# Four waits moved to their readers, six weight blocks asked for singly, a sum placed behind a product

### What is the reference?

```python
shift1, scale1, gate1, shift2, scale2, gate2 = _modulation(cond, p['w_ada'], p['b_ada'])
h = _rmsnorm(x, p['norm1_g']) * (1.0 + scale1) + shift1
proj = h @ p['w_in']                      # y_rg | x_rg | u | v, 1024 each
...
xc = _centred_dwconv(x_rg, p['conv_w'], p['conv_b'])
hf, hf_last = _rglru_dir(xc, h0[:, 0], ..., False)   # gates, then a scan
hb, hb_last = _rglru_dir(xc, h0[:, 1], ..., True)
rg_out = jax.nn.gelu(y_rg) * (hf + hb)
ch_out = _chunk_sgu(uv[..., :D_CH], uv[..., D_CH:], p['sgu_w'], p['sgu_b'], n_chunks)
mix = jnp.concatenate([rg_out, ch_out], axis=-1) @ p['w_out']
x = x + gate1 * mix
h2 = _rmsnorm(x, p['norm2_g']) * (1.0 + scale2) + shift2
ff = jnp.square(jax.nn.relu(h2 @ p['w_ff1'])) @ p['w_ff2']
x = x + gate2 * ff
...
y = _rmsnorm(x, final_g)
```

### What does the change do?

In the opening, the `x` products that become possible with a modulation block are issued one block later. The gate weights `gao` and `gio` are loaded after the last opening block instead of after the third. In the output projection's first channel tile of each token group, the wait for the last `cho` tiles stands before the ninth matmul and names the tiles that are read. ScalarE waits for the cleared pads before the first exponential of a head's gates instead of before the tanhs, and for the sum of head 6 instead of head 7 before `u` of head 1. The last six blocks are waited for one at a time, and the sum over the first tile's squares is a product later.

```diff
--- before.py
+++ after.py
@@ -485,11 +485,12 @@
                 mod_block(v, k)
                 seen.append((v, k))
             if i_ >= 4:
-                x_progress(known_chunks(seen))
+                x_progress(known_chunks(seen[:-1]))
         for v, k in open_rest:
             mod_block(v, k)
+            x_progress(known_chunks(seen))
             seen.append((v, k))
-            x_progress(known_chunks(seen))
+        x_progress(16)
         for h in range(2):
             b = open_bank(4 + h, "xo", h, 2)
             product(b, lambda c: wx[h][:, c, :], lambda c: hTo[:, c, 1024:1026], 2).then_inc(bk.full[b], 1)
@@ -640,11 +641,14 @@
                     for ti, (o_, n_) in enumerate(TILES):
                         a = g * GRP + o_
                         b = open_bank(None, "o", g, f, ti)
-                        if g + n_i + js + ti == 0:
-                            sb, su = bk.of("s", 7, 2)
-                            E.wait_ge(bk.free[sb], su)
-                        product(b, lambda c: w[:, c, js * 128:(js + 1) * 128],
-                                lambda c: (gy if c < 8 else cho)[:, c % 8, a:a + n_], n_).then_inc(bk.full[b], 1)
+                        for c in range(16):
+                            if c == 8 and n_i + js == 0:
+                                for t in range(a // 512, (a + n_ - 1) // 512 + 1):
+                                    sb, su = bk.of("s", 7, t)
+                                    E.wait_ge(bk.free[sb], su)
+                            i = E.matmul(ps(b, n_), lhsT=w[:, c, js * 128:(js + 1) * 128],
+                                         rhs=(gy if c < 8 else cho)[:, c % 8, a:a + n_], start=c == 0, stop=c == 15)
+                        i.then_inc(bk.full[b], 1)
                         if g == 1 and n_i + js + ti == 0:
                             stat_tile("x0", 0)
                             stat_tile("x0", 1)
@@ -686,13 +690,17 @@
                     b = ff2_tile(f, w, ti)
                 leave_at_bank(("ff2", g, hf * 16 + f), b)
             if last:
-                held = [take(("ff2", g, hf * 16 + f)) for f in range(10, 16)]
+                held = []
                 for ti in range(2):
                     for j in range(6):
+                        if ti == 0:
+                            held.append(take(("ff2", g, hf * 16 + 10 + j)))
                         b = ff2_tile(10 + j, held[j], ti)
                         if ti == 1:
                             leave_at_bank(("ff2", g, hf * 16 + 10 + j), b)
-                    stat_tile("y1", ti)
+                            if j == 0:
+                                stat_tile("y1", 0)
+                stat_tile("y1", 1)
 
 
     def act(E):
@@ -799,8 +807,6 @@
             u = 2 * h + d
             ta, ti, m_ = st_(h, d)
             g = d * 8 + h
-            if u < 4:
-                E.wait_ge(cleared.h, cleared.at(u))
             if u >= 3:
                 E.wait_ge(uscan.h, uscan.at((u - 3) // 2, (u - 3) % 2, 2))
             if u >= 4:
@@ -812,6 +818,8 @@
             a, m = ta[:, 2:1546], m_[:, 2:1546]
             b, n = bk.of("g", h, d, 0, 2)
             E.wait_ge(bk.free[b], n)
+            if u < 4:
+                E.wait_ge(cleared.h, cleared.at(u))
             E.activation(out=m, in_=a, func=AF.Exp, bias=c1f[:, g:g + 1], scale=c1f[:, g:g + 1]).then_inc(gate.h, gate.up(h, d, "m"))
             E.wait_ge(gate.h, gate.at(h, d, "m"))
             E.activation(out=a, in_=a, func=AF.Exp, bias=c1h[:, g:g + 1], scale=c1h[:, g:g + 1]).then_inc(gate.h, gate.up(h, d, "a"))
@@ -832,7 +840,7 @@
                     sb, su = bk.of("s", h - 3, t)
                     E.wait_ge(bk.free[sb], su)
                 elif h > 0 and t == 0:
-                    E.wait_ge(uout.h, uout.at(7, "sum"))
+                    E.wait_ge(uout.h, uout.at(6, "sum"))
                 b = await_bank("u", h, t)
                 E.activation(out=gu[h % 3][:, t * 512:(t + 1) * 512], in_=ps(b), func=AF.Gelu_apprx_tanh).then_inc(bk.free[b], 1)
 
@@ -1351,7 +1359,7 @@
 
         for key in ring.order if ring else ():
             load(key)
-            if key == ("ada", 1, 1):
+            if key == ("ada", 0, 7):
                 E.dma_start(out=gao[:, :, :].rearrange("p a b -> p (a b)"), in_=gao_w).then_inc(gao_in, 16)
                 E.dma_start(out=gio[:, :, :].rearrange("p a b -> p (a b)"), in_=gio_w).then_inc(gio_in, 16)
             if key == GOW_AFTER[0]:
```

### What does the profiler show before the change?

One profiled execution on the slowest core, in us unless ns is written; L12 is line 12 of the kernel. 1 busy time (PEld: TensorE's weight loads), 2 busy tenths in 40 slices (PEclk: granted clock), 3 DMA queues, 4 the chain that ended last, 5 costly groups with the idle time before them and its releaser, 6 DMA issues.

```text
span 2223.3 us, 33994 instructions; the slowest of 8 cores (2213.1 to 2223.3 us)
## 1 busy us (share of the span) xinstructions
PE 2090.3 (94%) x13648; PEld 1260.1 (57%) x13648; DVE 829.5 (37%) x1167; ACT 572.8 (26%) x849; POOL 126.8 (6%) x243
## 2 busy tenths in 40 slices
PE   6766979999999999999999999999999999999986
PEld 5543425555665565665565665565665565665544
DVE  2554877998323485421111221124321111221115
ACT  3328867887111221110001111011110001111000
POOL 0000100010000000000000000000000000000000
PEclk9876979999999999999999999999999999999998
DMA  9988765677628996897555555556895555555523
GB/s 231 242 190 133 129 99 103 119 118 137 133 45 184 206 186 131 144 172 124 108 99 98 109 97 99 109 96 140 181 211 98 108 98 99 109 97 100 108 39 114
DMA packets 52714, 285.81 MB, mean 129 GB/s; under 512 B 6096, under 2 KB 9296, under 8 KB 26192
## 3 DMA queue, kind: packets, MB, share of 16 engines
q0 software_dynamic: 34416, 224.15, 58.6%
q1 hardware_dynamic: 18144, 59.48, 8.2%
HBM read 488.85 MB, written 18.89 MB: 228 GB/s over the span
## 4 chain that ended last, share of the span: by engine, by line
PE 88%; DMA 4%; DVE 4%; ACT 2%; issue 2%; DVEq 0%; SPq 0%; ACTq 0%; POOLq 0%
PE ps L413 49%; PE ps L678 30%; PE ps L546 4%; DMA w_ada<-w_ada 2%; PE ps L476 2%; DMA xso<-x_oth 1%; PE ps L464 1%; PE ps L434 1%; DVE xA L1258 1%; PE ps L537 1%; DVE OMH L1081 0%; DVE uxc L1048 0%; DMA w_ff<-w_ff 0%; DVE oxc L1048 0%; PE ps L516 0%
## 5 line engine op out<-in xcount | busy, mean ns | idle before, releaser
L678 PE MATMUL ps<-aT,w_ff 128*128 128x512 bf16 (+1 forms) x4096 | 671.4, 327 | 9.1 <-DMA w_ff<-w_ff 9.1
L413 PE MATMUL ps<-h2T,w_ff 128*128 128x512 bf16 (+1 forms) x4096 | 667.9, 326 | 0.0
L678 PEld LDWEIGHTS ps<-aT,w_ff 128*128 128x128 bf16 x4096 | 402.5, 98 | 278.2 <-issue 14.1
L413 PEld LDWEIGHTS ps<-h2T,w_ff 128*128 128x128 bf16 x4096 | 400.1, 98 | 264.5
L956 ACT ACTIVATE aT<-ps 128x512 bf16<-128x512 f32 (+1 forms) x256 | 125.1, 491 | 873.3 <-DVE ps L1293 873.3
L1293 DVE TENSOR_SCALAR ps<-ps 128x512 f32<-128x512 f32 (+1 forms) x256 | 144.3, 565 | 468.9 <-PE ps L413 468.9
L1309 DVE SCALAR_TENSOR_TENSOR xA<-ps,modT,xA 128x512 f32<-128x512 f32 (+1 forms) x128 | 79.0, 617 | 561.7 <-PE ps L678 561.6
L919 ACT ACTIVATE sq<-xA 128x512 f32<-128x512 f32 (+1 forms) x90 | 47.1, 523 | 357.8 <-DVE xA L1309 288.4
L1343 POOL DMA_DIRECT2D w_ff<-w_ff x128 | 67.6, 528 | 1236.8 <-PE ps L413 630.7
L413 PE MATMUL ps<-gy,w_out 128*128 128x256 bf16 (+1 forms) x512 | 94.4, 328 | 4.1 <-DVE cho L1206 4.1
L476 PE MATMUL ps<-sqo,ones 128*128 128x256 f32 x320 | 78.8, 409 | 18.7 <-ACT sqo L739 18.7
(11 more groups left out here) (136 smaller groups left out, 1402.4 us busy)
## 6 DMA issues: line engine op xcount, KB each, us to landing
w_ff<-w_ff POOLq DMA_DIRECT2D x128, 1024.0 KB, 8.4
w_ada<-w_ada POOLq DMA_DIRECT2D x48, 1024.0 KB, 12.2
w_out<-w_out POOLq DMA_DIRECT2D x16, 1024.0 KB, 13.8
xso<-x_own SPq DMA_DIRECT2D x6, 2048.0 KB, 18.7
xso<-x_oth SPq DMA_DIRECT2D x4, 2048.0 KB, 25.6
xA<-x_res SPq DMA_DIRECT2D x16, 384.0 KB, 17.9
xB<-x_res SPq DMA_DIRECT2D x16, 384.0 KB, 47.9
x1s<-xB SPq DMA_DIRECT2D x16, 384.0 KB, 5.7
```

Source lines behind the costliest of these rows:

```text
L413: i = E.matmul(ps(b)[:, at0:at0 + n], lhsT=lhs(c), rhs=rhs(c), start=c == 0, stop=c == 15)
L678: i = E.matmul(ps(b, n_), lhsT=w[:, k, :], rhs=aT[:, k, o_:o_ + n_], start=k == 0, stop=k == 31)
```

### How fast was the old version?

| what | value |
|---|---|
| median time of 3 runs | 2223.09 us (2220.82 to 2484.4) |
| profiled execution: time; span of its slowest core | 2224.82 us; 2223.3 us |
| TensorE matmul busy (PE) | 2090.3 us, 94% |
| VectorE, ScalarE busy (DVE, ACT) | 829.5 us, 572.8 us |
| share of the chain that ended last: PE, DMA, DVE, ACT | 88%, 4%, 4%, 2% |
| feed-forward products, lines 678 and 413 | 671.4 us and 667.9 us of PE |
| PE idle before the output projection, ended by DVE's `cho` (L1206) | 4.1 us |
| DMA engines busy between 80 and 150 us | 0.89 to 1.02 |

### Faster or slower?

Faster: a run takes 1.5% less time than it did.

The changed kernel takes 2189.59 us (median of 4 runs, 2189.22 to 2267.49). Its ratio to the kernel before is 0.9854, with a 95% interval of 0.9825 to 0.9882: about 32 us less. Executions in which one die was disturbed are left out of every ratio, so the upper ends of the quoted spans do not enter it.

The account below looks back on a forecast made before the run. The prediction took TensorE, 94% busy, as the bound, so only its waits could be won back: 12 + 4 + 5.5 + 6, about 27 us less, giving 2196 us, range 2185 to 2208 us.

Parts of the forecast that it names:

- the opening: Start of the kernel: x products overlap the last modulation load, moving some of TensorE's chunk waits; 6 us less.
- The last six blocks: Last blocks of the second feed-forward product: 9.1 us weight wait goes whole, plus 3 us of slow matmuls; 12 us.
- the sum over the squares: Final sum: 2.8 us wait and slow matmuls give TensorE about 6 us; 4 us counted.
- the gates: Middle: ScalarE's tanhs run during the clears, shortening the gate product's 5.5 us wait for ScalarE; 3 us.
- the output product: Middle: first output product fills the 4.1 us wait for the last gated chunk with half its matmuls; about 2.5 us.
- The idea that VectorE keeps a part: Final sum: VectorE must take the reciprocal before its rows and keeps some of TensorE's 6 us, leaving 4 us.
- The feared late gate weights: Opening, strongest slower case: gate weights queued behind the last modulation load land 10.87 us late; with other losses 2237 us.
- ScalarE's wait for the sum of head 6 instead of head 7: Before u of head 1: the wait for the seventh head's sum is not among the waits and counts nothing.

### Why was the prediction right or wrong?

**The main cause.** The kernel became about 32 us faster because TensorE, which works 94% of the span, lost four idle times and half-speed matmuls behind them. The largest is the wait for the last six weight blocks of the second feed-forward product: with all six waited for at once again, the last pass of that product took 178.3 us instead of 167.3, 11.0 us more, and the kernel 2203.1 us instead of 2189.6 (timed later). Then come the first gates on ScalarE (7.5 us, and 1.4 us in a later stage, when undone), the first output product (5.0 us between the two traces) and the sum over the squares (3.1 us when undone). The prediction of 2196 us had the direction, and its range of 2185 to 2208 us held the time. That its sum of 27 us came so near is in part luck: the opening was counted too high by some 4 us and the gates and the output product too low by 5 and 2.5 us.

**The last six blocks: right.** The prediction took 9.1 us of wait and 3 us of slow matmuls behind it, 12 us in all. With the six asked for together again, 9.07 us of idle time and 1.7 us of slow matmuls came back on one core, and about the same on the others. When the wait was filled with 44 matmuls, the clock stayed at 1.00 and the same 224 matmuls behind it took 45.10 instead of 46.81 us, so idle time is what costs the clock. In the kernel before, the slow matmuls cost more (core 3):

```profile
2134.71 44.30 PE L678 MATMUL ps<-aT,w_ff 128*128 128x512 bf16 x192 [9.06 <-DMA w_ff<-w_ff]
```

At full clock these 192 would take an estimated 41.6 us (45.10 us for the 224, less 3.51 us for the 32 of them that have 256 columns), so 2.7 us were lost there, close to the predicted 3. The sixth block could only be fetched into a place that the product just before had left (its transfer was issued 0.6 us behind that product), so it could not be hidden while all six were asked for together; needed five products later, it costs nothing. The Trainium skill, "TensorE: Matmul & The Clock Gate", section "Why this matters for your kernels", warns that idle gaps between bursts of matmuls bring the engine back to its half rate. The rows here agree: the granted clock was 0.56 and 0.58 around the wait of 9.07 us, and 1.00 where it was filled.

**The sum over the squares: right within its scatter.** The prediction took 6 us on TensorE of which VectorE keeps 2, so 4 us. Put back alone, the sum cost 3.1 us in the median: the wait of 2.8 us on all cores, and slow matmuls on three, where it cost 4.5 to 6.0 us. In the kernel before, the sum itself ran slow on six of the eight cores (2.05 instead of 1.10 us). The last pass of the feed-forward product became 16.2 us shorter by the whole change, 2.1 us more than the 11.0 and 3.1 us that its two parts showed singly; the two slow stretches of the kernel before, longer behind the blocks and on more cores behind the sum, are of that size, which is worked out and was not tried. The idea that VectorE keeps a part did not show: behind the last product the span grew from 16.1 to 16.7 us, and it was 16.7 us with the sum put back too.

**The gates: the step that failed.** The prediction priced this part from the wrong row. It took the 5.5 us wait of the gate product for ScalarE and allowed 3 us of it. That wait is still there with 5.4 us, because ScalarE reaches those tanhs only after other work, when the pads that VectorE clears for them are all but done (it waited 0.17 us for them before the change). What went is the next wait, 5.4 us before an `x` product of the third head. Both stand in the timelines of the kernel before (core 3, TensorE and ScalarE):

```profile
305.48 2.90 PE L537 MATMUL ps<-uxb,gow 128*128 128x512 bf16 x5 [5.54 <-ACT TA L811]
...
318.48 9.93 PE L413 MATMUL ps<-hT,w_x 128*128 128x512 bf16 x32 [5.38 <-ACT TA L811]
```

```profile
303.35 1.28 ACT L811 ACT_TABLE_LOAD   x1 [0.17 <-DVE MH L1090]
...
317.65 1.85 ACT L811 ACTIVATE TA<-ps,hba 128x512 f32<-128x512 f32 x3 [6.10 <-DVE MH L1090]
```

The seven PSUM banks in use held six gate tiles and the first `x` tile, and ScalarE, standing 6.1 us before the clears of the second direction, freed none. Up to the first `y` product the kernel became 8.0 us shorter, about 5.4 us of wait and 2.8 us of half-speed products; with the clears put back before the tanhs, 7.5 us of it returned. The prediction saw the mechanism, the tanhs running while VectorE clears, and took it for a fraction of a wait. Where the freed banks were what TensorE waited for, the whole wait went, and the half-speed products with it.

**The output product: right in direction, half the size.** The prediction let the first eight matmuls fill part of the 4.1 us wait and counted 2.5 us. It passed over the tile: the first token group reads only the first two tiles of the last head, so the wait for the third could go whole. With the wait at the ninth matmul but for the last tile, the output projection took 3.3 us longer, 2.37 us of idle time and slow matmuls; so the place brought 1.7 us and the tile 3.3 us.

**The opening: too much, by a wrong step too.** The prediction counted 6 us for `x` products that overlap with the last modulation load. In every kernel timed here, the last `x` product of the opening started 4.9 to 5.3 us behind the landing of that load, on every core, so the load sets the end. It was issued 7 us earlier and took 16.82 instead of 10.87 us. What was issued between 165 and 186 us (engine that issues, KB each, median us from issue to landing), before and after:

```profile
w_ada<-w_ada POOLq DMA_DIRECT2D x2, 1024.0 KB, 11.1
w_xo<-w_x POOLq DMA_DIRECT2D x3, 512.0 KB, 13.5
```

```profile
w_ada<-w_ada POOLq DMA_DIRECT2D x2, 1024.0 KB, 14.0
w_xo<-w_x POOLq DMA_DIRECT2D x3, 512.0 KB, 18.5
gao<-gao_w POOLq DMA_DIRECT2D x1, 256.0 KB, 18.1
gio<-gio_w POOLq DMA_DIRECT2D x1, 256.0 KB, 19.2
```

From 160 to 190 us the DMA engines were busy with a share of 0.97 to 1.01 before and 1.02 to 1.03 after. The change itself put more beside the last load: the block ahead of it was issued 0.9 us before it instead of 5.4, and the gate weights, `gao` and `gio`, 0.5 and 1.0 us behind it. How much each of these takes was not tried by itself. TensorE's waits fell from 25.2 to 21.6 us for chunks and from 15.8 to 8.6 for modulation blocks, and rose from 18.7 to 24.7 for squares, and the matmuls that sum the squares took 83.7 instead of 78.8 us. Two kernels with the old opening end it at medians of 190.7 and 191.2 us, six with the new one at 188.2 to 190.6 us: 1.3 us in the mean, which is not clear of the scatter, and not 6. The feared late gate weights cost nothing: they landed by 188.4 us, and the first product that reads them started at 198.0 us.

**The rest.** The stretch from the last `y` to the last `u` product became 1.5 us shorter, which no term had; its instructions are the same, and 48 matmuls ran in 10.52 instead of 12.01 us. With the clears put back before the tanhs, 1.4 us of it returned. ScalarE's wait for the sum of head 6 instead of head 7 was counted as nothing; it was not tried by itself, and no wait in either trace belongs to it.

### What carries over to other kernels?

When TensorE is the bottleneck, price each of its waits with the half-speed matmuls that may follow it (1.5 to 2.9 us here), and follow each wait to the instruction that releases it before choosing the row: two waits for the same line of ScalarE stood one behind the other here, and only the second was in reach. A wait belongs at the first instruction that reads the data and should name the tile that it reads; both halves of that paid (1.7 and 3.3 us). Buffers that are asked for together put the transfer of the last one in the open when its place comes free only with the use just before them (9.1 us here). Where the DMA engines are busy throughout, ask what else will be in flight before counting on an earlier issue: here 7 us earlier became 1.4 us.

### What was not expected of the hardware?

The same short idle times lowered the clock on some cores and not on others. The wait of 2.83 us before the sum was followed by a sum of 2.05 us on six cores of the kernel before and 1.10 us on two. The wait of 2.4 us that came back in the output projection lowered it on seven cores and not on the eighth. In the `u` stage, gaps of only 0.32 and 0.17 us among small matmuls were followed by slow products in the kernel before (granted clock 0.50 from 553.4 to 556.0 us), and by full-speed ones in the kernel after (1.00 at the same place); timelines of core 3 of each:

```profile
552.49 0.38 PE L621 MATMUL ps<-wsT,vt 128*128 128x128 bf16 x4 [0.32 <-issue]
553.04 0.59 PE L621 MATMUL ps<-wsT,vt 128*128 128x128 bf16 x4 [0.17 <-issue]
553.42 12.01 PE L413 MATMUL ps<-hT,w_u 128*128 128x512 bf16 x48
```

```profile
536.53 0.38 PE L622 MATMUL ps<-wsT,vt 128*128 128x128 bf16 x4 [0.32 <-issue]
537.08 0.38 PE L622 MATMUL ps<-wsT,vt 128*128 128x128 bf16 x4 [0.17 <-issue]
537.31 10.52 PE L413 MATMUL ps<-hT,w_u 128*128 128x512 bf16 x48
```

The slow stretch appears on six of eight cores in each of the two kernels that wait for the clears before the tanhs, and on no core of the other six kernels. That the gaps lowered the clock is not shown, and why a wait at 310 us should decide the clock at 550 us stays open.
